# Final norm's weights loaded as fifteen short transfers near the end, in place of one long transfer in the middle

## The diff under test

The single load of `fw` ahead of expert 24's turn is taken out. Fifteen loads of 2, 3, ... 15 and 9 rows (128 in all) are issued between the loads of the next to last and of the last down matrix, each with its own signal. VectorE's wait counts 15 signals in place of one. The rows, their place and their bytes are the same.

```diff
+        FINAL_ROWS = (*range(2, 16), 9)
+        assert sum(FINAL_ROWS) == P
...
             for n in range(1, E - 1):
-                if n == 24:
-                    sp_.wait_ge(S["accrd"], 6 * max(BIAS_ROUND))
-                    dma(fw[:, :], A["final_norm_w"].partition_broadcast(P)).then_inc(S["rout_in"], 16)
                 matrix("gate", n + 1)
                 if n < E - 2:
                     matrix("down", n)
                 matrix("up", n + 1)
             matrix("down", E - 2)
+            sp_.wait_ge(S["accrd"], 6 * max(BIAS_ROUND))
+            first = 0
+            for rows in FINAL_ROWS:
+                dma(fw[first:first + rows, :], A["final_norm_w"].partition_broadcast(rows)).then_inc(S["rout_in"], 16)
+                first += rows
             q = order("down", E - 1)
             sp_.wait_ge(S["used"], q - 7)
             half("down", E - 1, 0, q)
...
-            dve.wait_ge(S["rout_in"], 96)
+            dve.wait_ge(S["rout_in"], 80 + 16 * len(FINAL_ROWS))
```

## The program it belongs to

```python
def rmsnorm(x, w):
    xf = x.astype(jnp.float32)
    y = xf * lax.rsqrt(jnp.mean(xf * xf, axis=-1, keepdims=True) + EPS)
    return (y * w.astype(jnp.float32)).astype(x.dtype)
...
    h = x + (merged @ p['w_o']).astype(x.dtype)
    h = h + moe(rmsnorm(h, p['norm2_w']), p['w_router'], p['b_router'], p['w_gate'], p['b_gate'],
                p['w_up'], p['b_up'], p['w_down'], p['b_down'])
...
# in moe, per block of an expert's tokens:
        gl = jnp.minimum(xblk @ w_gate[e] + b_gate[e], SWIGLU_LIMIT)
        ul = jnp.clip(xblk @ w_up[e] + b_up[e], -SWIGLU_LIMIT, SWIGLU_LIMIT)
        return ((ul + 1.0) * (gl * jax.nn.sigmoid(SWIGLU_ALPHA * gl))) @ w_down[e] + b_down[e]
...
    y_prompt = rmsnorm(hp, final_norm_w)
    y_sample = rmsnorm(hs, final_norm_w)
```

## Baseline

| What | Before |
|---|---|
| Time, median of 3 | 1402.21 us (1401.94 to 1402.61) |
| Span of the profiled execution | 1400.5 us |
| TensorE busy | 1335.9 us (95%) |
| VectorE busy | 463.5 us (33%) |
| ScalarE busy | 236.2 us (17%) |
| Moved by DMA | 455.21 MB, mean 325 GB/s |
| GB/s in the slices from 490 to 1365 us | 425 to 434 |
| Chain that ended last, by engine | PE 69%, DMA 27%, DVE 2%, ACT 1% |
| Last wait of TensorE for a transfer (L1231, last down matrix) | 1.0 us |

### Its profile

One profiled execution on the slowest core, in us unless ns is written; L12 is line 12 of the kernel. 1 busy time (PEld: TensorE's weight loads), 2 busy tenths in 40 slices (PEclk: granted clock), 3 DMA queues, 4 the chain that ended last, 5 costly groups with the idle time before them and its releaser, 6 DMA issues.

```text
span 1400.5 us, 16567 instructions
## 1 busy us (share of the span) xinstructions
PE 1335.9 (95%) x7269; PEld 670.6 (48%) x7269; DVE 463.5 (33%) x867; ACT 236.2 (17%) x472; POOL 0.2 (0%) x4
## 2 busy tenths in 40 slices
PE   7999999999999999999999999999999999999996
PEld 5656667655555543443444434344343443434432
DVE  3575264262112343232232232322223222232233
ACT  4434241230001211110110101011010110101112
POOL 0000000000000000000000000000000000000000
PEclk9999999999999999999999999999999999999999
DMA  9343431011926799999999999999999999999994
GB/s 339 131 136 124 121 69 63 0 61 60 311 88 261 297 428 432 431 431 430 428 433 431 432 431 429 432 430 431 432 431 428 434 430 431 429 432 430 425 427 182
DMA packets 59883, 455.21 MB, mean 325 GB/s; under 512 B 14980, under 2 KB 26409, under 8 KB 44704
## 3 DMA queue, kind: packets, MB, share of 16 engines
q1 hardware_dynamic: 59664, 454.05, 78.7%
q10 hardware_dynamic: 144, 0.07, 0.0%
HBM read 449.46 MB, written 4.64 MB: 324 GB/s over the span
## 4 chain that ended last, share of the span: by engine, by line
PE 69%; DMA 27%; DVE 2%; ACT 1%; issue 0%; ACTq 0%; DVEq 0%
PE ps L1169 30%; DMA sb_ring<-in_w_up_dram 24%; PE ps L823 9%; PE ps L629 9%; PE ps L1140 6%; PE ps L1049 3%; PE ps L837 3%; DMA sb_ring<-in_w_down_dram 2%; PE ps L600 2%; PE ps L672 1%; DVE sb_xg L2159 1%; PE ps L1208 1%; PE ps L918 1%; PE ps L1231 1%; PE ps L928 0%; PE ps L1070 0%
## 5 line engine op out<-in xcount | busy, mean ns | idle before, releaser
L1169 PE MATMUL ps<-sb_ring,sb_xg 128*64 128x512 f32 x2044 | 456.0, 599 | 31.0 <-DMA sb_ring<-in_w_up_dram 25.9
L1169 PEld LDWEIGHTS ps<-sb_ring,sb_xg 128*64 128x64 f32 x2044 | 142.0, 137 | 299.5 <-issue 258.4
L1169 PE MATMUL ps<-sb_ring,sb_hidT 128*64 128x512 f32 x992 | 218.9, 594 | 1.9 <-DMA sb_ring<-in_w_down_dram 1.9
L1169 PEld LDWEIGHTS ps<-sb_ring,sb_hidT 128*64 128x64 f32 x992 | 73.0, 137 | 134.4 <-issue 133.9
L823 PE MATMUL ps<-sb_xn,sb_ring 128*128 128x384 f32 x384 | 132.6, 491 | 0.0
L629 PE MATMUL ps<-sb_xn,sb_ring 128*128 128x384 f32 x384 | 126.3, 487 | 0.8 <-DVE sb_xn L1774 0.8
L2192 DVE TENSOR_TENSOR sb_hg<-ps,sb_biases 128x512 f32<-128x512 f32 x32 | 22.1, 691 | 286.4 <-PE ps L600 286.4
L629 PEld LDWEIGHTS ps<-sb_xn,sb_ring 128*128 128x128 f32 x384 | 72.1, 190 | 49.7 <-DVE sb_xn L1774 1.2
L823 PEld LDWEIGHTS ps<-sb_xn,sb_ring 128*128 128x128 f32 x384 | 71.1, 190 | 48.8 <-issue 3.6
L2230 DVE TENSOR_TENSOR sb_h<-sb_h,ps 128x512 f32<-128x512 f32 x90 | 56.5, 683 | 104.0 <-PE ps L1208 103.9
L1140 PEld LDWEIGHTS ps<-sb_onehot,sb_xn 128*128 128x128 f32 x720 | 81.5, 192 | 12.2 <-issue 12.2
(11 more groups left out here) (332 smaller groups left out, 1057.0 us busy)
## 6 DMA issues: line engine op xcount, KB each, us to landing
sb_ring<-in_w_down_dram SPq DMA_DIRECT2D x26, 4096.0 KB, 28.0
sb_ring<-in_w_up_dram SPq DMA_DIRECT2D x26, 4096.0 KB, 30.8
sb_ring<-in_w_gate_dram SPq DMA_DIRECT2D x25, 4096.0 KB, 31.7
sb_ring<-in_w_gate_dram SPq DMA_DIRECT2D x14, 2048.0 KB, 16.4
sb_ring<-in_w_in_dram SPq DMA_DIRECT2D x11, 2048.0 KB, 9.9
sb_ring<-in_w_up_dram SPq DMA_DIRECT2D x10, 2048.0 KB, 17.6
sb_ring<-in_w_down_dram SPq DMA_DIRECT2D x9, 2048.0 KB, 28.9
sb_ring<-in_w_down_dram SPq DMA_DIRECT2D x6, 1024.0 KB, 21.9
```

The source lines that it names most:

```text
L1169: last = mm(o, x(k), columns(kind if kind != "up1" or k < 4 else "up", w, i, j), start=(k == 0), stop=(k == KT8 - 1))
```

## Expected

From about 500 us on the weight stream was taken to bound the kernel; 1.2 us off in the middle and 1.2 us back at the end gave 1401.7 us, 8 times in 10 between 1400.6 and 1403.3.

## Timing with the edit

New time over old: 1.0021, so close to no change.

| What | Before | After |
|---|---|---|
| Time, median of 12 runs each | 1402.55 us | 1405.63 us |
| Ratio | | 1.0021, 95% interval 1.0013 to 1.0028 |
| Span of the profiled execution | 1400.5 us | 1402.4 us |
| TensorE busy | 1335.9 us | 1339.1 us |
| VectorE / ScalarE busy | 463.5 / 236.2 us | 463.5 / 236.5 us |

The kernel is slower by 3.1 us (1402.55 to 1405.63), which is outside the range that was forecast. The profiled execution of after is one of its quicker ones (1404.24 us), so the two spans show 1.9 us of it.

What follows compares the result with a forecast made beforehand.

Steps and rivals of the forecast that it cites:

- The bytes are only moved, so the sum is zero: 512 KB moved ahead of the last down matrix: 1.2 us off in the middle, 1.2 us back at the end.
- What is left is how rows fall on the engines, 1.1 us at most: Uneven rows on the 16 DMA engines at the stream's end: up to 1.2 us sooner or 1.1 us later.
- The strongest way to slower: each short transfer holds an engine for as long as its issue, 0.43 us: Fifteen transfers hold the late engines 6.5 us instead of 1.2, kernel about 1407.5 us; slower by over 0.2%: chance 0.05.
- The transfer costs 1.2 to 1.7 us in the middle, since the product behind it takes 8.78 us where its like takes 7.09: Final norm's weights at the old place: 1.2 us of stream at 430 GB/s, up to 1.7 us, on the path.
- Moving the transfer to the end is neutral: Late place, ahead of the last down matrix: the 1.2 us saved in the middle returns there, to first order zero.
- 6.5 forecast: Fifteen issues at 432 ns each delay the last matrix's issue by 6.5 us; 32.69 us of queue means nothing starves.

## Looking back

### Why the prediction was wrong

**Main cause.** Fifteen short transfers of consecutive rows make the weight stream that runs beside them slower, and this stream bounds the kernel. Beside the rows of the norm's weights the 16 KB packets of the stream took 794 ns (median) in place of 614 ns, and the rows 214 ns in place of 162 ns; together 2.86 us of all 16 engines, against 0.03 us beside the one long transfer. The kernel lost 3.1 us (1402.55 to 1405.63), 2.0 us of them visible as a later landing of the last matrix in the profiled execution. With the fifteen transfers put back at the old place in the middle, the shape alone, the kernel took 1405.65 us where before took 1402.82: 2.8 us, and packets of 32 KB went from 1216 to 1686 ns.

**"The bytes are only moved, so the sum is zero": this step failed.** I priced the rows at the stream's 430 GB/s wherever and however they go, so 1.2 us at the end for 1.2 us in the middle. In the shape of fifteen short transfers the same rows cost 2.8 us more than in one long transfer, measured at the old place. The bytes stayed the same, their price didn't: the engines were fully busy (share about 1.0) at 279 to 345 GB/s, where before moved 390 to 433. That showed in the changed trace as a full share with fewer GB/s, the sign of longer packets and not of missing work.

**"What is left is how rows fall on the engines, 1.1 us at most": the wrong property.** I looked at how many rows each engine gets. Eight transfers of 16 rows, which give every engine eight rows as the long transfer does, took 1405.32 us, 3.2 us above before on the same chip and 1.6 us above one long transfer at the same place. What decides is which partitions a transfer writes. With rows 0 to 63 in eight transfers of eight consecutive rows, and the rest in one transfer, the kernel took 1406.52 us; with the same eight transfers on every fourth partition 1404.89 us. The two intervals overlap, and it is the packets that show it: while only rows on every fourth partition ran, the 16 KB packets beside them took 615 ns; while only rows on consecutive partitions ran, 697 ns in the mean, rising to 788 ns and more within a microsecond. The reading that fits both is that an engine which writes partitions that another engine writes in the full-height loads slows the stream.

The Trainium skill has a layout that bears on it: its page "DMA: Bandwidth & Descriptors", section "The descriptor swizzle", says that in a transfer of 128 partitions each engine writes a fixed set of partitions in blocks of four, served by one port of SBUF, and "SBUF — State Buffer", section "Door 1: The DMA port swizzle", says which partitions share a port. The runs agree in that transfers in steps of four partitions left packets at 615 ns and those of consecutive ones did not. But no record here names an engine or a port, so the port itself is argued, not shown, and one thing doesn't fit two engines that meet at a port: on consecutive partitions the rows came one after the other, never two at once, and yet all 18 packets that started beside them in 0.8 us were longer (644 to 839 ns), not those of one engine. Nor did any run part this reading from another, that the engines of one short transfer crowd on few blocks of partitions; eight rows in steps of four on the other engines' partitions would. For the one transfer of 64 rows, with whose first row the packets began to grow, up to 1023 ns, it would have to be that its engines write other blocks than in a full-height load; that wasn't tried. Why the partitions matter stays open.

**"The strongest way to slower: each short transfer holds an engine for as long as its issue, 0.43 us": right side, wrong mechanism.** It priced the loss at 5.3 us (6.5 less 1.2). A cost of each transfer isn't what the runs show: eight transfers of 16 rows lost as much as fifteen (packets of 805 and 794 ns), and short transfers on every fourth partition nothing as long as they ran alone (packets of 615 ns).

**"The transfer costs 1.2 to 1.7 us in the middle, since the product behind it takes 8.78 us where its like takes 7.09": a misread row.** In the changed kernel, without any transfer there, the same product at the same time takes 8.77 us; and in the kernel before the rows of that load cross the engines only from 1157.1 to 1165.4 us, after this product. The windows show why, first before, then after (granted clock in the third column from the right):

```profile
1137.00:1139.00 2.00, 2.00 (x8) 0.70 (x6) 0.33 (x1) 0.00 (x0) 0.00 (x0) 0.50 0.99 426
```

```profile
1137.00:1139.00 2.00, 2.00 (x6) 0.48 (x4) 0.51 (x1) 0.00 (x0) 0.00 (x0) 0.50 1.10 475
```

TensorE's granted clock is 0.50 there, 1.2 GHz, in both kernels. A longer product is no sign of a late transfer until the clock has been read. The 1.2 us from the bytes did hold: after the old place the chain of the changed kernel runs 1.2 us ahead (1194.08 against 1195.24 us).

**"Moving the transfer to the end is neutral": not even that.** With one long transfer of 128 rows at the late place the kernel took 1403.75 us, 1.6 us above before (ratio 1.0012, 1.0003 to 1.0021), though no packet was slowed and the last matrix landed at the same time (1376.84 and 1376.89 us). TensorE came early, waited 2.39 us in place of 1.0, and at a granted clock of 0.52 behind the wait its next 24 matmul records (two to a matmul) took 7.07 us in place of 5.37. That rests on the trace alone: a run with filler matmuls in the wait kept the full clock (5.32 us) but held TensorE 1.7 us past the landing, and with 1404.26 us where before took 1402.82 it decides nothing. The two costs don't add up. In the changed kernel TensorE also falls to 0.50 after a wait of 2.66 us, but the last matrix lands at 1378.9 and the slow matmuls end at 1379.1, so at most 0.2 us of the half clock stands on the path; the late landing carries the rest. The line of this wait:

```profile
1373.78 5.35 PE L1173 MATMUL ps<-sb_ring,sb_hidT 128*64 128x512 f32 x16 [2.66 <-DMA sb_ring<-in_w_down_dram]
```

**What held.** The kernel is bound by the stream there; the fifteen issues took SyncE 5.30 us (6.5 forecast) and held the last matrix's load by about 1.4 us (1343.83, and 1342.39 with eight transfers), but starved nothing, with some 35 us of transfers in the queue ahead of it.

### What to carry to other kernels

Where a stream of full-height loads bounds the kernel, look at GB/s beside the DMA share: a full share at fewer GB/s means longer packets or smaller ones, and where the sizes are the same, a small transfer can be paid for by its neighbours' packets and not by its own bytes. Load a broadcast row to all 128 partitions in one transfer, as the stream itself is loaded, unless a trace shows that a split keeps the stream's packets at their length. And work taken off the stream ahead of a wait can come back as a longer wait and a half clock behind it, so read the granted clock beside every product that looks long.

### What the runs showed of the hardware that was not expected

- Short transfers are free or dear by the partitions that they write: 615 ns for a 16 KB packet beside rows on every fourth partition, 697 ns and rising beside rows on consecutive ones, and beside the fifteen transfers 794 ns. I had expected the rows' count for each engine to matter.
- Rows that came one at a time, on consecutive partitions, lengthened every 16 KB packet beside them (644 to 839 ns in place of 614).
- A transfer of 64 partitions is not as harmless as one of 128: packets grew from its first row on, to 1023 ns, with rows of short transfers on every fourth partition still running; beside 128 rows they took 617 ns.
- 2.39 us of waiting, at the end of a long busy stretch, was followed by half clock (7.07 us for matmuls of 5.37 us); before, the wait of 1.0 us at the same place was not.
- The sixteen engines end the stream some 8 us apart (in the kernel before, 16 packets are in flight at 1372.5 us, 9 at 1376, 4 at 1380 and none at 1382; DMA share 0.57 from 1374 us, 0.17 still at 1380 to 1382). Which are late no record shows.
